# The last stage of a hybrid encoder layer as two passes over pairs of token tiles, with seven block products in place of eight

### Which function is being tuned?

```python
ya = ya * jax.nn.silu(ag)
yb = yb * jax.nn.silu(bg)
mix = jnp.concatenate([ya, yb], axis=-1) @ w_out[i]     # 4096x1024 @ 1024x1024
h = DN_ALPHA * x + mix
h = h + jax.nn.sigmoid(h @ w_ple_gate[i]) * (p[i] @ w_ple_proj[i])   # 1024x1024, 256x1024
x = layer_norm(h, ln_g[i], ln_b[i])
```

### Which lines change?

The rows are taken in pairs of tiles, and both operands of each large product as 2 x 2 blocks: A11, A12, A21, A22 are 128 tokens x 512 of y or h, B11 to B22 are 512 x 512 of the weights. The seven products, by their number in the program, are P0 = A11 B11, P1 = S1 T1, P2 = S2 T2, P3 = S4 B22, P4 = S3 T3, P5 = A12 B21, P6 = A22 T4, with S1 = A21 + A22, S2 = S1 - A11, S3 = A11 - A21, S4 = A12 - S2 made by VectorE, and T1 = B12 - B11, T2 = B22 - T1, T3 = B22 - B12, T4 = B21 - T2 made by GpSimd while attention A starts and kept in DRAM. PSUM bank 0 collects P0, then P2, P4 and P6 on top, bank 1 collects P1, then P3; the results are read in between: first quarter P0 + P5, then (P0 + P2) + (P1 + P3), (P0 + P2 + P4) + P1, and P0 + P2 + P4 + P6.

Pass one makes h for all 16 pairs and stores it to DRAM; pass two loads it and does the gate, the p product and the norm. The seven weight blocks of w_gate take the places of those of w_out between the passes. A tile of the gate's left side is transposed per block (28 transposes of 128x128 per pair in place of 16). The core of the diff, with sections left out:

```diff
+PT = 2 * P
+PAIRS_C = SEQ // PT
+BLOCKS = 7
...
+        tw_d = scratch("tw_d", [2, 4, 4, P, 512])
+        h_d = scratch("h_d", [SEQ, D_MODEL])
...
+        def y_block(q, i):
+            g = g_c[q % 2]
+            if i in (1, 2, 3, 4):
+                return mixed[i - 1]
+            k, u = {0: (0, 0), 5: (4, 0), 6: (4, 1)}[i]
+            return g[:, k:k + 4, u * P:u * P + P]
 
...
+            def load_c_block(w, i):
+                if i in (0, 3, 5):
+                    r0, c0 = {0: (0, 0), 3: (H, H), 5: (H, 0)}[i]
+                    src = (w_out, w_gate)[w][r0:r0 + H, c0:c0 + H].rearrange("(k p) c -> p k c", p=P)
+                else:
+                    src = tw_d[w, {1: 0, 6: 1, 2: 2, 4: 3}[i]].rearrange("k p c -> p k c")
+                sp.dma_start(c_raw[i], src).then_inc(c_loaded[i], 16)
+
+            def columns(q):
+                return slice(q * PT, q * PT + PT)
+
+            def load_two(q):
+                sp.dma_start(two[:, :, :], ya_d[:, :, :, :, columns(q)].rearrange("k c h d t -> (h d) (k c) t")
+                             ).then_inc(two_loaded, 16)
+
+            def load_r(q):
                 for hd in range(2):
                     sp.dma_start(r_c[hd * HEAD:hd * HEAD + HEAD, :, :],
-                                 r_d[:, hd, cols].unsqueeze(0).to_broadcast([HEAD, KT, P])).then_inc(r_loaded, 16)
-                sp.dma_start(y_raw[:, s, KT // 2:KT, :], yb_d[:, cols].rearrange("(k p) t -> p k t", p=P)
-                             ).then_inc(y_loaded[s], 16)
-
-            def load_p(t, s):
-                sp.dma_start(p_raw[:, s, :, :], pT[:, bass.ds(t * P, P)].rearrange("(k p) t -> p k t", p=P)
-                             ).then_inc(p_loaded[s], 16)
-
-            def load_x(t, slot):
-                sp.dma_start(h[slot][:, :], x[bass.ds(t * P, P), :]).then_inc(xn_loaded[slot], 16)
+                                 r_d[:, hd, columns(q)].unsqueeze(0).to_broadcast([HEAD, KT, PT])).then_inc(r_loaded, 16)
+
+            def load_g(q):
+                sp.dma_start(g_c[q % 2][:, :, :], g_d[:, columns(q)].rearrange("(k p) t -> p k t", p=P)
+                             ).then_inc(g_loaded[q % 2], 16)
+
+            def load_yb(q):
+                sp.dma_start(yb[q % 2][:, :, :], yb_d[:, columns(q)].rearrange("(k p) t -> p k t", p=P)
+                             ).then_inc(yb_loaded[q % 2], 16)
+
...
+            def load_rows(src, q, n):
+                sp.dma_start(h[:, h_slot(q), :, :], src[n * PT:n * PT + PT, :].rearrange("(u p) c -> p u c", p=P)
+                             ).then_inc(h_loaded[h_slot(q)], 16)
+
+            def store_rows(q):
+                sp.wait_ge(h_part, BLOCKS * (q + 1))
+                sp.dma_start(h_d[q * PT:q * PT + PT, :].rearrange("(u p) c -> p u c", p=P), h[:, h_slot(q), :, :]
+                             ).then_inc(h_stored[h_slot(q)], 16)
 
...
+            for q in range(PAIRS_C):
+                if q > 0:
+                    store_rows(q - 1)
+                if q + 2 < PAIRS_C:
+                    sp.wait_ge(blk_split, BLOCKS * (q + 1))
+                    load_g(q + 2)
+                if q + 3 < PAIRS_C:
+                    if q + 3 == PAIRS_C // 2:
+                        sp.wait_ge(brecip_stored, 16 * 8)
+                    sp.wait_ge(y_ready, 2 * (q + 2))
+                    load_yb(q + 3)
+                if q + 2 < PAIRS_C:
+                    if q > 0:
+                        sp.wait_ge(h_stored[h_slot(q - 1)], 16 * h_turn(q - 1))
+                    load_rows(x, q + 2, q + 2)
+                if q + 3 < PAIRS_C:
+                    sp.wait_ge(g_scaled, q + 3)
+                    load_r(q + 3)
+                    sp.wait_ge(y_ready, 2 * (q + 2) + 1)
+                    load_two(q + 3)
+                if q == PAIRS_C - 2:
+                    sp.wait_ge(y_ready, 2 * PAIRS_C)
+                    sp.dma_start(wp_raw[:, :, :], w_ple.rearrange("(k p) c -> p k c", p=P)).then_inc(wp_loaded, 16)
+                    for n in range(2):
+                        load_p(n)
+                    sp.wait_ge(blk_split, BLOCKS * (PAIRS_C - 1))
+                    for dst, src in ((lng, ln_g), (lnb, ln_b)):
+                        sp.dma_start(dst[:, :], bass.AP(tensor=src.tensor, offset=0, ap=[[0, P], [1, D_MODEL]])
+                                     ).then_inc(ln_loaded, 16)
+                    sp.wait_ge(h_stored[h_slot(q - 1)], 16 * h_turn(q - 1))
+                    load_rows(h_d, PAIRS_C, 0)
+                if q == PAIRS_C - 1:
+                    for i in range(BLOCKS):
+                        sp.wait_ge(prodc_done, block_count(q, i))
+                        load_c_block(1, i)
+                        if i == 2:
+                            sp.wait_ge(h_stored[h_slot(q - 1)], 16 * h_turn(q - 1))
+                            load_rows(h_d, PAIRS_C + 1, 1)
...
+            pool.wait_ge(prod_done, 98 * GROUPS)
+            pool.wait_ge(w_split, 72 * GROUPS)
+            for w in range(2):
+                for k in range(4):
+                    n = 4 * w + k
+                    if n > 0:
+                        pool.wait_ge(t_stored, 16 * n)
+                    for row in range(2):
+                        pool.dma_start(tmix[:, 2 * row:2 * row + 2, :],
+                                       (w_out, w_gate)[w][row * 512 + k * P:row * 512 + k * P + P, :]
+                                       .rearrange("p (n c) -> p n c", n=2)).then_inc(t_loaded, 16)
+                    b11, b12, b21, b22, t3 = (tmix[:, i, :] for i in range(5))
+                    pool.wait_ge(t_loaded, 32 * (n + 1))
+                    pool.tensor_tensor(t3, b22, b12, ALU.subtract).then_inc(t_mixed, 1)
+                    pool.wait_ge(t_mixed, 4 * n + 1)
+                    pool.tensor_tensor(b12, b12, b11, ALU.subtract).then_inc(t_mixed, 1)
+                    pool.wait_ge(t_mixed, 4 * n + 2)
+                    pool.tensor_tensor(b22, b22, b12, ALU.subtract).then_inc(t_mixed, 1)
+                    pool.wait_ge(t_mixed, 4 * n + 3)
+                    pool.tensor_tensor(b21, b21, b22, ALU.subtract).then_inc(t_mixed, 1)
+                    pool.wait_ge(t_mixed, 4 * n + 4)
+                    pool.dma_start(tw_d[w, :, k].rearrange("n p c -> p n c"), tmix[:, 1:5, :]).then_inc(t_stored, 16)
+
+            def join(q):
+                halves = two[:, :, :].rearrange("p (k c) t -> p k c t", c=2)
+                pool.wait_ge(two_loaded, 16 * (q + 1))
+                pool.tensor_tensor(halves[:, :, 0, :], halves[:, :, 0, :], halves[:, :, 1, :], ALU.add).then_inc(y_joined, 1)
+
+            def scale_gate(q):
+                g = g_c[q % 2][:, :, :]
+                pool.wait_ge(g_loaded[q % 2], 16 * (q // 2 + 1))
+                pool.wait_ge(r_loaded, 32 * (q + 1))
+                pool.tensor_tensor(g, g, r_c[:, :, :], ALU.mult).then_inc(g_scaled, 1)
+
+            def gate_y(q):
+                g = g_c[q % 2]
+                halves = two[:, :, :].rearrange("p (k c) t -> p k c t", c=2)
+                pool.wait_ge(y_joined, q + 1)
+                pool.wait_ge(g_scaled, q + 1)
+                pool.tensor_tensor(g[:, 0:4, :], g[:, 0:4, :], halves[:, :, 0, :], ALU.mult).then_inc(y_ready, 1)
+                pool.wait_ge(yb_loaded[q % 2], 16 * (q // 2 + 1))
+                pool.tensor_tensor(g[:, 4:8, :], g[:, 4:8, :], yb[q % 2][:, :, :], ALU.mult).then_inc(y_ready, 1)
+
...
+            def keep_m5(bank, q):
+                act.wait_ge(prodc_done, block_count(q, 1))
+                if q > PAIRS_C:
+                    act.wait_ge(gate_sum, 3 * (q - PAIRS_C))
+                elif q > 0:
+                    act.wait_ge(h_part, BLOCKS * (q - 1) + 5)
+                act.activation(m5[:, :], psum[:, bank, :], ACT.Copy).then_inc(m5_done, 1)
+
+            def h_block_hi(n, i):
+                at = BLOCKS * n + i
+                act.wait_ge(hT_done, at + 1)
+                act.activation(blk_hi[i], psum[:, 6 + at % 2, :].rearrange("p (k t) -> p k t", t=P), ACT.Copy
+                               ).then_inc(blk_hi_done, 1)
+
...
+            def c_piece_lo(n):
+                i, k = n % 14 // 2, slice(n % 2 * 2, n % 2 * 2 + 2)
+                dve.wait_ge(c_hi_done, n + 1)
+                dve.tensor_tensor(c_lo[i][:, k, :], c_raw[i][:, k, :], c_hi[i][:, k, :].bitcast(f32), ALU.subtract
+                                  ).then_inc(c_split, 1)
+
+            def mix_y(q):
+                g = g_c[q % 2]
+                a11, a12, a21, a22 = (g[:, k:k + 4, u:u + P] for u in (0, P) for k in (0, 4))
+                dve.wait_ge(y_ready, 2 * (q + 1))
+                if q > 0:
+                    dve.wait_ge(blk_split, block_count(q - 1, 4))
+                mix_blocks(4 * q, a11, a12, a21, a22)
+
+            def mix_blocks(done, a11, a12, a21, a22):
+                s1, s2, s4, s3 = mixed
+                dve.tensor_tensor(s1, a21, a22, ALU.add).then_inc(mixed_done, 1)
+                dve.wait_ge(mixed_done, done + 1)
```

(317 more changed lines are left out.)

562 lines of the change are left out of this document (250 added, 312 removed).

### What does the profiler show before the change?

One profiled execution on the slowest core, in us unless ns is written; L12 is line 12 of the kernel. 1 busy time (PEld: TensorE's weight loads), 2 busy tenths in 40 slices (PEclk: granted clock), 3 DMA queues, 4 the chain that ended last, 5 costly groups with the idle time before them and its releaser, 6 DMA issues. The chain is left out here.

```text
span 2567.7 us, 37923 instructions
## 1 busy us (share of the span) xinstructions
PE 2472.8 (96%) x13620; PEld 2158.5 (84%) x13620; DVE 1701.1 (66%) x3215; ACT 1196.3 (47%) x2438; POOL 380.1 (15%) x226
## 2 busy tenths in 40 slices
PE   6999999999999999999999999979999999999997
PEld 4779888888889888899999998867888888888886
DVE  7887788868886888388888886884343434343434
ACT  4343434343434443288888887973232323232322
POOL 0100000000000000000000000132535353535351
PEclk9999999999999999999999998989999999999998
DMA  3655265535653564666665547976444545444440
GB/s 128 210 158 159 101 206 168 160 111 191 183 138 129 188 178 123 200 201 201 209 197 181 171 135 258 323 221 133 120 116 119 116 119 116 118 117 120 115 110 25
DMA packets 352693, 402.52 MB, mean 157 GB/s; under 512 B 83856, under 2 KB 257056, under 8 KB 346784
## 3 DMA queue, kind: packets, MB, share of 16 engines
q1 hardware_dynamic: 348544, 390.34, 51.4%
q0 software_dynamic: 4000, 10.25, 1.2%
HBM read 265.50 MB, written 136.07 MB: 156 GB/s over the span
## 5 line engine op out<-in xcount | busy, mean ns | idle before, releaser
L1655 DVE TENSOR_TENSOR y_lo<-y_raw,y_hi 128x1024 fp32r<-128x1024 f32 x32 | 39.2, 1225 | 390.0 <-ACT y_hi L1152 390.0
L939 POOL DMA_DIRECT2D yb_d<-y_b x32 | 20.4, 637 | 1582.7 <-ACT y_b L1194 1573.5
L1555 DVE CUSTOM_DVE_ANT_0 prob<-psum,bias 128x640 f32<-128x640 f32 (+4 forms) x256 | 199.1, 778 | 74.8 <-issue 74.2
L1123 ACT ACTIVATE prob<-prob,small 128x640 f32<-128x640 f32 (+4 forms) x256 | 203.9, 797 | 62.1 <-DVE small L1555 62.1
L994 ACT ACTIVATE wop_hi<-w_raw 128x512 fp32r<-128x512 f32 x272 | 165.4, 622 | 132.8 <-DVE w_raw L1293 104.4
L1757 PE MATMUL psum<-xs_lo_b,wop_hi 128*128 128x512 f32 x528 | 206.2, 391 | 0.0
L1757 PE MATMUL psum<-wo_hi,y_hi 128*128 128x512 f32 x512 | 203.5, 397 | 2.2 <-DVE wo_lo L1650 1.5
L1571 DVE TENSOR_TENSOR pt_lo<-psum,pt_hi 128x640 fp32r<-128x640 f32 (+4 forms) x256 | 199.2, 778 | 4.1 <-ACT pt_hi L1132 4.1
L1757 PE MATMUL psum<-wo_lo,y_hi 128*128 128x512 f32 x512 | 200.5, 392 | 0.0
L1757 PE MATMUL psum<-wo_hi,y_lo 128*128 128x512 f32 x512 | 200.4, 391 | 0.0
L1757 PE MATMUL psum<-wg_hi,hT_hi 128*128 128x512 f32 x512 | 199.4, 390 | 0.0
(11 more groups left out here) (213 smaller groups left out, 6461.0 us busy)
## 6 DMA issues: line engine op xcount, KB each, us to landing
w_raw<-in_w_blocks SPq DMA_DIRECT2D x152, 256.0 KB, 4.2
qk_d<-stage_out SPq DMA_DIRECT2D x72, 512.0 KB, 4.5
v_d<-stage_out SPq DMA_DIRECT2D x64, 320.0 KB, 2.3
bq_d<-stage_out SPq DMA_DIRECT2D x64, 256.0 KB, 3.9
g_d<-stage_out SPq DMA_DIRECT2D x64, 256.0 KB, 2.3
ya_d<-y_a SPq DMA_DIRECT2D x128, 128.0 KB, 2.5
bq<-bq_d SPq DMA_DIRECT2D x32, 512.0 KB, 5.5
y_two<-ya_d SPq DMA_DIRECT2D x32, 512.0 KB, 4.7
```

The lines of the kernel that those rows point to most:

```text
L939: pool.dma_start(yb_d[pair * P:pair * P + 4 * HEAD, t0:t0 + 4 * CHUNK].rearrange("(h d) t -> d h t", d=HEAD), y_b[y_rows(d), d % 2, :, :]) ...
L1123: act.activation(prob[:, r, NBW - n * P:NBW], prob[:, r, NBW - n * P:NBW], ACT.Exp, bias=a_low(r), scale=-1.0, accum_out=a_sum[:, s, t:t + ...
L1555: dve.tensor_tensor_reduce(out=prob[:, r, NBW - n * P:NBW].rearrange("p (a b) -> p a b", a=2), in0=psum[:, 0:2, 0:n * P // 2], in1=bias[:, ...
L1655: dve.tensor_tensor(y_lo[:, :, :], y_raw[:, s, :, :], y_hi[:, :, :].bitcast(f32), ALU.subtract).then_inc(y_split, 1)
```

### How fast was the old version?

| | before |
|---|---|
| time, median of 3 (us) | 2572.09 |
| span of the profiled execution (us) | 2567.7 |
| busy share PE / DVE / ACT / POOL | 96% / 66% / 47% / 15% |
| last stage, rough window (us from the start) | 1735 to 2567 |
| DMA bytes, mean rate | 402.52 MB, 157 GB/s |

### What was expected?

TensorE was taken to set the last stage's pace: 69 us less, about 54 after fine waits (5) and weight reload (10), then 30 given back to the ring, so 24 us less, about 2547 us; 8 in 10 between 2505 and 2605.

### Did it help?

Change in run time: +3.8%.

The kernel became slower: 2670.8 us (median of four runs, 2669.28 to 2673.32) against 2572.53 us, a ratio of 1.0382 with a 95% interval from 1.0367 to 1.0397. The prediction was 2547 us with a range from 2505 to 2605.

A forecast was written before the change was run, and what follows sets the result against it.

The forecast's parts named there:

- The saving in matmuls: Last stage, both large products: 384 fewer matmuls (87 us) less 192 more transposes (21 us); 747 against 816 us, 69 less.
- the forecast of 19.1: Pass one, by TensorE alone: 84 matmuls at 0.227 us each take 19.1 us per pair.
- The 15 us set aside: Fine waits in pass two (5 us) and reload of the gate's weights between the passes (10 us), leaving about 54 us saved.
- The supply of pass one: Pass one's transfers: 5.8 MB per pair in 19.1 us, 300 GB/s; called the doubtful part, helped by packets twice as long.
- the forecast of 27.6: Pass two, by TensorE alone: 84 + 24 matmuls and 28 transposes take 27.6 us per pair.
- The ring through GpSimd: Pass one: gate's values land, GpSimd works, then next loads are issued; about 21 us per pair, 30 us given back.
- its strongest case for the other side: Pass one: the ring takes 25 us per pair, losing 95 us; kernel about 2612 us; slower overall given 0.22.
- 3 MB take some 11 us: Pass one, the ring's transfer term: loads issued after GpSimd's work move 3 MB in some 11 us.
- VectorE's sums "fit beside both": Both passes: VectorE's extra 128x512 sums, each half of 1.21 to 1.23 us, fit beside the other work.

### Why was the prediction wrong?

**The main cause.** The kernel became 98 us slower because in pass one a broadcast load of the softmax reciprocals (16 rows of 1 KB from DRAM, each copied to 64 partitions, 1.05 MB per pair) runs at about 84 GB/s and holds back all other transfers for some 13 us, inside a ring that has to close once per pair. In the changed kernel the gate's values took 17.1 us to land and a pair took 30.1 us, where its matmuls need 19.0. With the same bytes read from 1024 different rows of another tensor, and nothing else changed, the gate's values landed after 9.2 us, a pair took 23.0 us and the kernel 2574 us, level with the 2573 us before the change. Without the load it was 2573.4 us as well. With the slow load kept and only the gate's load issued ahead of it, the kernel took 2624.0 us and a pair 26.4 us, so load and ring cost the time together.

**The saving in matmuls: right.** The step was that 84 in place of 96 matmuls per product and pair, less 192 more transposes, takes 69 us off TensorE (its two workings, 87 less 21 and 816 less 747, differ by 3 us of rounding). With the slow load and GpSimd's arithmetic both out of the way, the kernel took 2503.2 us, 69.6 us less than before the change, and a pair of pass one 19.01 us against the forecast of 19.1. That run leaves work out, so it shows what TensorE allows and not what this kernel can reach. The 15 us set aside for fine waits and for the reload of the weights were not needed: from 1765 to 2480 us TensorE waited for 0.4 us in all. The supply of pass one, called the doubtful part, also had the right size, 303 GB/s for 300 forecast, with the DMA engines in use for 0.96 of the time. Pass two in the changed kernel repeats every 27.8 us (its products at 2469.67, 2497.50, 2525.32 us) against the forecast of 27.6, and TensorE waits for nothing in it.

```profile
2469.67 2.78 PE psum L2250 x12
...
2497.50 2.75 PE psum L2250 x12
```

**The ring through GpSimd: right mechanism, wrong size. This is the step that failed.** The prediction named the ring (the gate's values land, GpSimd scales, joins and multiplies, only then are the next loads issued), and priced it at 21 us per pair, 30 us in all; its strongest case for the other side had 25 us per pair and 2612 us in all. It was 30.1 us. GpSimd's part was sized well: 9.8 us forecast for scaling, join and first multiply, 9.3 us measured. The term that failed is "3 MB take some 11 us": the gate's values alone took 17 to 18 us to land, and issuing the load of y and the store of h ahead of them took another 3.2 us, which the sum had at nothing (with different rows in the reciprocals' load that store was issued in 0.4 us and not 2.7). One rate had been used for all transfers, and what the broadcast does had not been asked.

**The rows that said it stood in the profile before** (DMA issues, 2000 to 2400 us: count, KB each, median us to landing):

```profile
y_two<-ya_d SPq DMA_DIRECT2D x16, 512.0 KB, 4.6
g_c<-g_d SPq DMA_DIRECT2D x16, 512.0 KB, 6.1
r_c<-r_d SPq DMA_DIRECT2D x32, 256.0 KB, 9.8
y_raw<-yb_d SPq DMA_DIRECT2D x16, 256.0 KB, 12.2
```

The reciprocals' 256 KB transfers had a median of 9.8 us to landing, while 512 KB of y, issued before them, had 4.6 us; the 256 KB issued right behind them took 12.2 us. There they cost nothing, because a tile had 25.5 us of matmuls and the DMA engines were busy for 47%. The change cut the matmul time over the same transfers (two tiles took 51 us, a pair of pass one takes 19 us) and gave the broadcast to that pass alone. A slow transfer off the critical path became the path.

**VectorE's sums "fit beside both": wrong in pass one.** This is the second limit, hidden behind the first. In the traces, VectorE's sums with two SBUF operands end only after the GpSimd instruction beside them. With the reciprocals' load made fast, the sum of h and the stored product took 3.6 us in the mean, not the 0.69 us it takes alone. The timeline (start, duration) of VectorE, and then that of GpSimd, in that kernel:

```profile
1879.09 4.37 DVE L1846 TENSOR_TENSOR h<-h,m 128x512 f32<-128x512 f32 x1
1883.38 2.88 DVE L1829 TENSOR_TENSOR blk_lo<-mixed,blk_hi 128x512 fp32r<-128x512 f32 x1
1886.19 0.67 DVE L1846 TENSOR_TENSOR h<-h,psum 128x512 f32<-128x512 f32 x1
...
1878.30 4.61 POOL L1046 TENSOR_TENSOR g<-g,r_c 128x2048 f32<-128x2048 f32 x1 [9.69 <-DMA g<-g_d]
1882.86 2.85 POOL L1040 TENSOR_TENSOR two<-two 128x1024 f32<-128x1024 f32 x1
1885.79 2.73 POOL L1053 TENSOR_TENSOR g<-g,two 128x1024 f32<-128x1024 f32 x1
```

The first sum ends at 1883.46 us, 0.55 us after GpSimd's multiply ends at 1882.91; the second ends at 1886.26, after GpSimd's join ends at 1885.71. The third, with a PSUM operand, takes 0.67 us although GpSimd's multiply runs beside it. The Trainium skill, page "SBUF — State Buffer", section "Who interferes with whom", states that a VectorE instruction with two SBUF inputs contends with a GpSimd instruction that reads SBUF, over shared ports that are an exclusive lock, and that one with at most one SBUF input does not (outside VectorE's two-port modes). The trace agrees, 3.6 against 0.68 us. Here TensorE then waited 25.1 us for VectorE's residual sums between 1850 and 2150 us. With GpSimd's arithmetic nearly left out it waited for nothing between 1850 and 2000 us and the kernel was 71 us faster. In the changed kernel as it stands this did not show in pass one, since GpSimd worked while TensorE and VectorE stood still. In pass two the stretched sums are there (2.5 and 2.8 us for two of the four block sums), and cost nothing, because TensorE is full.

**What is not settled.** The step from 23.0 to 19.0 us per pair was measured with GpSimd's arithmetic left out, which ends the contention and shortens the ring together. TensorE's waits were for VectorE, which speaks for the contention. With the reciprocals' load made fast, issuing the gate's load ahead of it did not help (23.1 us per pair, 2578.9 us), but that speaks for neither, because GpSimd then waited for the reciprocals' load. The two are also tied to each other, as one instruction each of GpSimd, VectorE and SyncE shows in the kernel with different rows in the reciprocals' load:

```profile
1888.49 2.79 POOL L1055 TENSOR_TENSOR g<-g,yb 128x1024 f32<-128x1024 f32 x1
1889.59 2.23 DVE L1829 TENSOR_TENSOR blk_lo<-g,blk_hi 128x512 fp32r<-128x512 f32 x1
1891.85 0.37 SPq L839 DMA_DIRECT2D g<-g_d  x1
```

VectorE's split ended at 1891.82 us, 0.54 us after GpSimd's multiply, and the next load of the gate's values, which waits for that split to free its buffer, went out 0.03 us later. A run that keeps the ring's length and takes away only the contention was not made. Why a broadcast of few rows runs at 84 GB/s, with half of the DMA engines' time in use, is not shown either, only that the source decides it.

**TensorE's clock was a consequence.** In the changed kernel's pass one it stood at 0.50 (1.2 GHz) for the first 5 us or so after an idle of 8.6 us, and then at 1.00 (2.4 GHz). The ring that set the period does not run through TensorE, and where TensorE had no gaps the clock was at 1.00 throughout. With the reciprocals' load made fast it was 0.94 to 0.97 in pass one, after waits for VectorE of up to 3.9 us; how much of the step from 23.0 to 19.0 us per pair that is, no run separates.

### What carries over to other kernels?

Before matmul time is cut over an unchanged supply, list each transfer of the stage with its own time from issue to landing and its own bytes, and look for one whose rate is far below the others': it stays slow when the compute that hid it is gone. Then draw the ring of buffer, engine and queue order, and price it with those landing times, not with a mean rate. When VectorE work is added next to GpSimd work, count the sums whose two operands both lie in SBUF, and let one operand come from PSUM where that is possible.

### What did the runs show of the hardware that was not expected?

- A load that reads 16 rows of 1 KB from DRAM and writes each to 64 partitions moved at about 84 GB/s with a DMA share of 0.50. The same bytes and packets from 1024 different rows of another tensor landed in 6.0 us (median of the 512 KB halves) in place of 12.0.
- While it ran, transfers on another engine's queue did not get past it: the core's rate stayed at 69 to 91 GB/s and went to 401 GB/s when it was through, and moving it to ScalarE's queue changed nothing (2672.8 us).
- VectorE's 128x512 sums with both operands in SBUF took 1.3 to 3.6 us in the means of the three groups that fell beside GpSimd's work, and 0.70 us without it; GpSimd's own 128x1024 operations went from 2.34 us (in the changed kernel, where VectorE stood mostly still beside them) to 2.7 to 2.9 us.
